# A decoder block on one core: the compressed branch's gate moved into its probabilities, its banks emptied by ScalarE, and the HGRN factors taken per head, half of them ahead of the score masks

## What was changed

VectorE multiplies the compressed branch's reciprocal sums by the branch's gate before it scales the probabilities. ScalarE copies the transposed probabilities and the four banks of the product, without a gate. The HGRN factors become one instruction per head (scalar times tensor times tensor, 128 columns); the first tile's eight stand ahead of the score masks, the second tile's behind the last use of the probabilities.

```diff
@@ ScalarE
             exponentials(0)
             exponentials(1)
+            act.wait_ge(pcT_done, 1)
+            act.activation(pcT.rearrange("p t o q -> p (t o q)"), bank[7][:, :], ACT.Copy).then_inc(pcT_ready, 1)
+            for tau in range(T):
+                for o in range(2):
+                    act.wait_ge(oc_done, 2 * tau + o + 1)
+                    act.activation(YN[:, tau, 512 * o:512 * o + 512], bank[4 + o][:, :], ACT.Copy).then_inc(oc_used, 1)
             split_y_act(act, 0)
@@ VectorE
             dve.tensor_scalar(rst, rst, 1.0 / 128, EPS, ALU.mult, ALU.add).then_inc(hg_ms, 1)
 
+            def hg_scaled(tau):
+                for h in range(HH):
+                    o = PJ[:, tau, h * 128:h * 128 + 128]
+                    ins = dve.scalar_tensor_tensor(o, o, rst[:, tau * 8 + h:tau * 8 + h + 1],
+                                                   PJ[:, tau, HG0 + h * 128:HG0 + h * 128 + 128], ALU.mult, ALU.mult)
+                    if h == HH - 1:
+                        ins.then_inc(hg_final, 1)
+
+            dve.wait_ge(silu_ready, 2)
+            dve.wait_ge(hg_root, 1)
+            run(dve.reciprocal(rst, rst))
+            hg_scaled(0)
+
...
             dve.wait_ge(sc_exp, 1)
+            dve.wait_ge(gates_ready, 2)
...
             run(dve.reciprocal(sm, sm))
+            run(dve.tensor_tensor(sm, sm, gates[:, :, :, 0], ALU.mult))
...
-            dve.wait_ge(pcT_done, 1)
-            dve.tensor_copy(pcT.rearrange("p t o q -> p (t o q)"), bank[7][:, :]).then_inc(pcT_ready, 1)
-            dve.wait_ge(gates_ready, 2)
-            for tau in range(T):
-                for o in range(2):
-                    dve.wait_ge(oc_done, 2 * tau + o + 1)
-                    dve.tensor_tensor(YN[:, tau, 512 * o:512 * o + 512].rearrange("p (h d) -> p h d", h=8),
-                                      bank[4 + o][:, :].rearrange("p (h d) -> p h d", h=8),
-                                      gates[:, tau, 8 * o:8 * o + 8, 0].unsqueeze(2).to_broadcast([P, 8, DK]),
-                                      ALU.mult).then_inc(oc_used, 1)
-            dve.wait_ge(oc_used, 4)
-
...
-            dve.wait_ge(hg_root, 1)
-            run(dve.reciprocal(rst, rst))
-            dve.wait_ge(silu_ready, 2)
-            for tau in range(T):
-                o = PJ[:, tau, 0:HG].rearrange("p (h v) -> p h v", h=HH)
-                run(dve.tensor_tensor(o, o, rst[:, tau * 8:tau * 8 + 8].unsqueeze(2).to_broadcast([P, HH, 128]), ALU.mult))
-                dve.wait_ge(dve_chain, chain_value["dve"])
-                dve.tensor_tensor(PJ[:, tau, 0:HG], PJ[:, tau, 0:HG], PJ[:, tau, HG0:HG0 + HG],
-                                  ALU.mult).then_inc(hg_final, 1)
-
+            hg_scaled(1)
+            dve.wait_ge(oc_used, 4)
             turn_dve(dve, 8, HG, 0, 1, [bank[6], bank[7]])
```

## What the kernel has to compute

```python
# hgrn2_mixer, at its end
gate = jax.nn.silu(g.astype(jnp.float32)).reshape(B, S, HG_HEADS, HG_VDIM)
o = rmsnorm(o, out_gain) * gate
...
# nsa_mixer, one block of queries
m_c = cmp_end[None, :] <= t[:, None]
s_c = jnp.einsum('bgrqd,bcgd->bgrqc', qr, kc) * scale
p_c = jax.nn.softmax(jnp.where(m_c, s_c, NEG), axis=-1) * m_c
o_c = jnp.einsum('bgrqc,bcgd->bgrqd', p_c, vc)
...
o = gq[..., 0:1] * o_c + gq[..., 1:2] * o_s + gq[..., 2:3] * o_w
```

## Where the time went without the edit

| | before |
|---|---|
| time, median of 3 runs | 1582.5 us (1579.05 to 1582.84) |
| the profiled execution, its own time | 1584.32 us |
| its span | 1582.2 us |
| mean granted TensorE clock | 0.967 |
| TensorE busy (matmuls) | 1467.5 us, 93% |
| VectorE busy | 534.2 us, 34% |
| ScalarE busy | 376.7 us, 24% |
| moved by DMA | 489.59 MB, mean 309 GB/s |
| chain that ended last | TensorE 79%, DMA 10%, VectorE 6%, ScalarE 2% |

### One profiled run, no edit

The page is one execution under the profiler, slowest core; times in us unless marked ns, Lnnn a source line. Parts: engine busy times, 40 slices in busy tenths (PEclk is TensorE's granted clock), DMA queues, the critical chain, the costliest instruction groups (busy, mean ns, idle before and its releaser), DMA issues.

```text
span 1582.2 us, 17736 instructions
## 1 busy us (share of the span) xinstructions
PE 1467.5 (93%) x6912; PEld 875.1 (55%) x6920; DVE 534.2 (34%) x800; ACT 376.7 (24%) x594; POOL 39.3 (2%) x58
## 2 busy tenths in 40 slices
PE   6999999977789997999999999999999999999996
PEld 5788888766568775435345435435435335335332
DVE  5854444366677754021121121121121121121113
ACT  5554354334343532101011011001001001001003
POOL 2000000120010000000000000000000000000000
PEclk9999999989799998999999999999999999999998
DMA  8555555502111258999999999999999999999996
GB/s 301 169 190 201 194 186 194 181 21 87 53 53 55 86 178 327 376 419 420 421 420 421 422 421 422 422 422 422 423 421 422 422 422 422 423 422 421 422 415 255
DMA packets 101562, 489.59 MB, mean 309 GB/s; under 512 B 8417, under 2 KB 12721, under 8 KB 52609
## 3 DMA queue, kind: packets, MB, share of 16 engines
q1 hardware_dynamic: 100560, 484.75, 76.8%
q0 software_dynamic: 944, 4.07, 0.8%
HBM read 486.70 MB, written 2.10 MB: 309 GB/s over the span
## 4 chain that ended last, share of the span: by engine, by line
PE 79%; DMA 10%; DVE 6%; issue 2%; ACT 2%; SPq 0%; DVEq 0%; ACTq 0%
PE bank L1184 21%; PE bank L1240 14%; DMA ring<-in_moe_w_up 10%; PE bank L1163 8%; PE bank L769 8%; PE bank L770 8%; PE bank L771 7%; PE bank L1222 2%; PE bank L992 1%; PE bank L945 1%; PE bank L1067 1%; PE bank L1259 1%; PE bank L1196 1%; DVE scr L2081 1%; ACT scr L1572 1%
## 5 line engine op out<-in xcount | busy, mean ns | idle before, releaser
L1184 PE MATMUL bank<-ring,xg 128*64 128x512 f32 x2032 | 457.9, 594 | 10.5 <-DMA ring<-in_moe_w_up 9.5
L1184 PEld LDWEIGHTS bank<-ring,xg 128*64 128x64 f32 x2032 | 152.7, 137 | 291.5 <-issue 262.3
L1240 PE MATMUL bank<-ring,scr 128*64 128x512 f32 x960 | 225.6, 622 | 15.1 <-ACT scr L1572 15.1
L769 PE MATMUL bank<-w_hi,x_hi 128*128 128x512 f32 x416 | 162.9, 392 | 5.1 <-DVE w_lo L329 5.1
L329 DVE TENSOR_TENSOR w_lo<-ring,w_hi 128x2048 fp32r<-128x2048 f32 x52 | 118.9, 2290 | 134.4 <-ACT w_hi L323 134.4
L770 PE MATMUL bank<-w_hi,x_lo 128*128 128x512 f32 x416 | 162.4, 390 | 0.0
L771 PE MATMUL bank<-w_lo,x_hi 128*128 128x512 f32 x416 | 162.3, 390 | 0.0
L1240 PEld LDWEIGHTS bank<-ring,scr 128*64 128x64 f32 x960 | 75.3, 142 | 139.2 <-issue 133.8
L2099 DVE TENSOR_TENSOR proj<-proj,bank 128x512 f32<-128x512 f32 x120 | 73.0, 679 | 178.0 <-PE bank L1222 178.0
L323 ACT ACTIVATE w_hi<-ring 128x2048 fp32r<-128x2048 f32 x52 | 99.3, 1914 | 137.6 <-PE bank L771 132.1
L2074 DVE TENSOR_SCALAR xg<-bank,gain 128x256 f32<-128x256 f32 x64 | 31.0, 484 | 233.0 <-PE bank L1163 233.0
(11 more groups left out here) (295 smaller groups left out, 1410.4 us busy)
## 6 DMA issues: line engine op xcount, KB each, us to landing
ring<-in_moe_w_up SPq DMA_DIRECT2D x128, 1024.0 KB, 18.0
ring<-in_moe_w_down SPq DMA_DIRECT2D x128, 1024.0 KB, 15.9
ring<-in_moe_w_gate SPq DMA_DIRECT2D x126, 1024.0 KB, 17.2
ring<-in_w_in SPq DMA_DIRECT2D x52, 1024.0 KB, 4.8
ring<-in_w_out SPq DMA_DIRECT2D x16, 1024.0 KB, 5.9
scr<-in_x SPq DMA_DIRECT2D x2, 1024.0 KB, 6.9
ring<-in_cmp_w_k SPq DMA_DIRECT2D x2, 1024.0 KB, 5.1
ring<-in_cmp_w_v SPq DMA_DIRECT2D x2, 1024.0 KB, 5.3
```

The costliest lines, as they stand in the source:

```text
L769: pe.matmul(acc, xh, w_hi, start=start, stop=False)
L1184: last = pe.matmul(bank[w][64 * u:64 * u + 64, :], xg[:, c, (2 * i + u) * SLOTS:(2 * i + u + 1) * SLOTS], expert_slot(k, pair)[:, cc * NCH ...
L1240: last = pe.matmul(bank[2 + n][64 * u:64 * u + 64, :], hT[:, c, 64 * u:64 * u + 64], expert_slot(k, pair)[:, n * NCH:(n + 1) * NCH], start ...
```

## Forecast, written ahead of the run

It took one chain of single steps, with TensorE waiting for VectorE, to set the pace where the change acts, and transfers to limit the expert stage. -6.1 - 0.8 + 0.25 = -6.7 us gave 1575.8 us, range 1572.0 to 1579.5.

## Measured

New time over old: 0.9944, so faster.

| | before | after |
|---|---|---|
| time, median | 1582.1 us (1579.05 to 1582.84, 4 runs) | 1572.59 us (1572.22 to 1572.96, 4 runs) |
| profiled execution, its own time | 1584.32 us | 1572.96 us |
| its span | 1582.2 us | 1570.9 us |
| mean granted clock | 0.967 | 0.979 |

The ratio is 0.9944, with a 95% interval of 0.9926 to 0.9961: between 6.2 and 11.7 us less. Timed once more in five rounds, the changed kernel took 1572.75 us beside 1582.51, ratio 0.9946 (0.9932 to 0.9959).

What follows compares the result with a forecast made beforehand.

Steps and rivals of the forecast that it cites:

- The gap: Between TensorE's last compressed-branch product and the HGRN transposes: 6.28 us idle before, 6.1 us of it predicted gone.
- one chain without slack: Where the change acts, a chain of single steps sets the pace, and TensorE waits for VectorE.
- one common term: Moving the HGRN factors and letting ScalarE empty the banks were together predicted to save 6.1 us before the transposes.
- The slip of the masks: First-half factors ahead of the score masks were to delay them by 1.6 us, absorbed before the second score product.
- its 0.29: VectorE's estimated time in us for one head's factor of 128, some 2.2 us for eight.
- VectorE's wait of 1.73 us: Idle time for the second score product, said not to depend on the masks; their slip was to vanish there.
- 0.25 longer: The gate's multiplication on VectorE was to add 0.25 us to the probabilities' path.
- The transposes at full clock: From the HGRN transposes' start, the turn was to take about 3.7 us at full clock, 0.8 less.
- the strongest way to lose the gain: Expert stream starts no earlier, or clock dips in the unit stage: 1583 us; 3% was given to slower.
- the shift: The transfer-limited expert stage, at 421 GB/s, was to move along whole, its stream starting on buffers the front frees.

## Looking back

### Why the prediction was right, and what its sum missed

**The main cause.** The kernel is 9.5 us faster (1582.1 to 1572.59) because VectorE's HGRN factors no longer stand between TensorE's last product of the compressed branch and its transposes of the HGRN output. TensorE idled 6.28 us there in both profiles of the kernel before, and not at all in both of the changed one. With the HGRN part of the change alone the kernel took 1572.28 us beside 1582.83, the whole gain; with the gate folded and ScalarE emptying the banks, but the factors left in their old place and form, it took 1582.24, and the gap was 6.03 us. Place and form of the factors were not timed apart. From the start of the first to the end of the last, the four wide instructions took 5.02 us and the sixteen narrow ones 4.37, so by these durations the form alone would have closed some 0.65 us of the gap, an estimate.

**The gap, predicted at 6.1 us, was 6.28.** The reading was right: one chain without slack, TensorE at its end. It didn't need ScalarE. The prediction gave the two parts of the change one common term; the runs show that VectorE can empty the four banks (0.69 us each) while the products run, and only the last eviction outlasts them, which the transposes don't wait for.

**The slip of the masks vanished, as predicted, but in part by luck.** Eight factors took 2.19 us (2.2 were estimated, though eight times its 0.29 is 2.3), and the mask chain started 1.5 us later. The prediction let VectorE's wait of 1.73 us for the second score product take this up. But that wait was there because the product began at the lower clock: its two parts took 1.92 and 1.54 us in the kernel before, and 1.27 and 1.02 in the changed one, where it came 1.7 us sooner, counted from the HGRN norm's root. Where the factors stood in their old place and it ran at full clock throughout, VectorE waited 0.16 us for it. So the way to the first of the four products got 0.16 us shorter, where 0.25 longer was predicted, though the gate's multiplication took 0.20. Beside kernels in which that product ran at full clock, the slip did cost time: counted from the scaling of the HGRN mean squares, the products started after 14.55 us in the changed kernel, after 13.16 with the factors in their old place, and after 12.47 with all 16 behind the probabilities. With all 16 there, the factors still ended 3.3 us before TensorE's last product, the first unit came 1.4 us earlier than in the changed kernel, and the kernel took 1573.4 us, not to be told from the changed one: the place ahead of the masks bought nothing.

**The transposes at full clock, predicted at 0.8 us, gave 0.8.** From the start of the transposes to the first unit it took 3.68 us instead of 4.48. With idle TensorE given products that nothing reads, and VectorE's chain otherwise kept, it took 3.59, and the kernel 1581.13 us beside 1582.83: the clock is worth something by itself, 1.7 us by the medians (interval 0.6 to 3.6), the units' part of it included.

**What the sum missed: 2.8 us of 9.5.** It came to 6.7 us, and the measured time lies 0.6 us above the lower end of its range. The step that was too small is the one that took only the transposes to gain from the clock. The four products themselves took 6.76 and 6.70 us before (clock 0.55 over them in the second profile). In the changed kernel the transposes followed 5.26 and 5.15 us behind their start (clock 0.69 in the second): 1.5 us less. And the 16 units of the selected and window branches took 102.8 us in both profiles before, 100.1 in both after. Before, about 95 us into them, the clock fell to 0.50 for at least five microseconds; in the profiled executions after it stayed at 1.00. The prediction had named a dip in this stage as the strongest way to lose the gain; the dip was there before and went.

The terms add up to more than the time. Up to the first unit the changed kernel was 8.7 us shorter (23.49 us instead of 32.23, from the scaling of the HGRN mean squares), and in the units 2.7: 11.4 us together, where the medians differ by 9.5 to 9.8. In the two profiles after, this local chain started 0.7 to 2.3 us later than in the two before (414.79 and 414.30 against 413.61 and 412.49), in a part of the kernel that isn't changed. With all factors behind the probabilities it started at 412.58, so the new instructions don't bring the delay by themselves; what does is open. The full 11.4 us would have given 1570.7 us, below the predicted range: that the time fell inside it is partly this offset.

**What stays open** is why the clock falls where it does. At the end of the units the gap doesn't decide it: the kernel with all factors behind had no gap and fell to 0.50 for five microseconds at the same place, and the one with TensorE busy in the gap had a shorter dip (0.72). Nor does it help to look at how busy TensorE was just ahead of the dip: 3.68 of 5 us before, 3.38 with all factors behind, where the clock fell, and 3.39 in the changed kernel, where it stayed at 1.00. The four products' 1.5 us are no clearer: with all factors behind the probabilities, and no gap, the transposes followed 5.94 us behind the products' start, and with the factors in their old place, but the gate folded and ScalarE emptying the banks, the products took 5.90 us. And two of six runs of the changed kernel were 4 us slower at a lower mean clock. The Trainium skill, "TensorE: Matmul & The Clock Gate", Part 1, says of the slow matmuls at a kernel's start that their number is "run-variable". The spread of these six runs would fit that, though it is not a start; the products' equal lengths in either pair of profiles, to 0.1 us, show rather little of it.

**The experts carried the shift through.** From the first dispatch table's start to the end of the span, before took 965.2 and 963.5 us, after 965.3 and 965.1. The first expert weights were asked for at 583.91 and 581.84 us before, at 572.95 and 572.21 after: this stage, limited by transfers (421 GB/s), starts earlier when the front frees its buffers earlier.

### What to carry to other kernels

Where an engine idles between two of its own stages, list what the engine that it waits for does there in program order, and move the work whose inputs were ready long ago into an earlier wait of that engine; here it didn't matter which engine did the rest. Ask of each part of a change alone whether it closes the gap: here one part did it all, and the other measured 0.9997. When a gap in TensorE goes, price the clock on both sides of it and in later stages too, with a range, since here five microseconds at half clock went with 2.7 to 3.2 us more in the units. And ask what a wait that is to absorb a slip is made of: this one was the lower clock's, and it was gone in the changed kernel.

### What the runs showed of the hardware that was not expected

Sixteen VectorE instructions of 128 columns with no wait between them, each multiplying by a scalar and a tensor, took 2.19 and 2.18 us for eight, 0.27 us apiece, though each is recorded at 0.343 us: neighbours overlap. The four wide instructions that they replaced took 1.22 to 1.23 us each, 4.90 in all; in each of the two pairs the second waited for the first. The Trainium skill, "VectorE: DVE Perf Modes", Rules for kernel authors, advises for chained operations: "Don't try to fuse for perf", and "Minimize op *count*, not sems". Here four times the count was 0.5 us shorter, and the measurement decides. Each fused instruction did two operations' work, so that 2048 columns were handled instead of 4096, and none waited; which of the two brought the 0.5 us was not tried.

A low stretch of the clock can return at the same place and length in two executions of one kernel (units of 102.79 and 102.80 us), and be absent from two executions of a kernel that differs only about a hundred microseconds upstream (100.13 and 100.11). Equal work ahead doesn't make it equal: the second score product took 1.92 us for its first part in the kernel before and 1.04 in one that differs only behind it.
